# Convolution stage: the grid projections as seven block products for each pair of channel tiles, with the sums on GpSimd and ScalarE

### What is the reference?

```python
z = jnp.matmul(h, w_in).astype(f32)                      # h: tokens x 1024
aq, ak, av, ag, alr, bq, bk, bv, bg, bbeta, bdec, mg = split_cols(z)
...
qkv = jnp.concatenate([bq, bk, bv], axis=-1)             # 1536 channels
qkv = jax.nn.silu(conv_grid(qkv, gdn_conv) if on_grid else conv_seq(qkv, gdn_conv))
bq = l2norm(qkv[..., :GDN_QK].reshape(b, t, GDN_HEADS, GDN_DK)) * (GDN_DK ** -0.5)
bk = l2norm(qkv[..., GDN_QK:2 * GDN_QK].reshape(b, t, GDN_HEADS, GDN_DK))
...
yb = rmsnorm(ob, gdn_onorm).reshape(b, t, GDN_V) * jax.nn.silu(bg)   # bg: 512 channels, grid tokens only
```

### Which lines change?

The grid part of the tiles 2 to 11 and of the four gate tiles is computed in seven pairs of tiles (p = 0 to 6, the last two being gates). Each pair is a 2x2 by 2x2 block product (output channels 128 + 128, inner dimension 512 + 512, tokens 256 + 256) in seven block products of four 256-column matmuls instead of eight such products. GpSimd makes four differences of the tokens once, four sums of weight blocks for each pair, and three sums of results for each convolution pair. Products 1, 6, 5 and 3 accumulate in one PSUM bank, 7 and 4 in a second, 2 in a third; ScalarE copies the state of the bank between two products. Its silu operations stand between these copies, and its copy times the middle tap now reads the finished sum from SBUF. For the gate pairs VectorE makes the sums. Two context tiles stand at the front of the stage.

```diff
+    def sum_of_tokens(g, i):
+        o, x, y = ((T1c, bf_, be_), (T2c, bh_, T1c), (T3c, bh_, bf_), (T4c, bg2_, T2c))[i - 1]
+        g.do.tensor_tensor(o, x, y, ALU.subtract).then_inc(sg, ng("cT", i))
+
+    def sums_for_pair(g, p, *only):
+        w, = weights(g, SLOT_OF[p])
+        a, b, c, d = pair_blocks(w, p)
+        s1, s2, s3, s4_ = SC[p % 2]
+        if p >= 2:
+            g.wait_ge(st, nt["cx", p - 2, 3])
+        for i, o, x, y, op in ((3, s3, a, c, ALU.subtract), (1, s1, c, d, ALU.add), (2, s2, s1, a, ALU.subtract), (4, s4_, b, s2, ALU.subtract)):
+            if not only or i in only:
+                g.do.tensor_tensor(o, x, y, op).then_inc(sg, ng("cS", p, i))
+
...
         ng.mark("at", "ya")
+        for i in (3, 1, 2, 4):
+            sum_of_tokens(g, i)
+            sums_for_pair(g, 0, i)
...
+    CI2 = AR[:, 42675:44211].rearrange("p (b n) -> p b n", b=2)
+    CIN = [CI2, CI]
+    T1c, T2c, T3c, T4c = (AR[:, 44211 + 1024 * i:45235 + 1024 * i].rearrange("p (k n) -> p k n", k=4) for i in range(4))
+    SC = [[x[:, 512 * i:512 * i + 512].rearrange("p (k n) -> p k n", k=4) for i in range(4)]
+          for x in (AR[:, 48307:50355], oB.rearrange("p a n -> p (a n)"))]
+    g1c, p7c, u2c = (AR[:, 50355 + 256 * i:50611 + 256 * i] for i in range(3))
+    assert Cv.b <= 42675 and 50355 + 768 <= TOT - 2048
+    be_, bf_, bg2_, bh_ = (hT[:, 4 * (i // 2):4 * (i // 2) + 4, 256 * (i % 2):256 * (i % 2) + 256] for i in range(4))
+    SLOT_OF, GATE_PAIR = (4, 5, 5, 6, 6, 7, 7), 5
+    IN_BANK = {1: "X", 6: "X", 5: "X", 3: "X", 7: "Y", 4: "Y", 2: "Z"}
+    FIRST_IN = (1, 7, 2)
+    GATE_BANKS = {(5, "X"): 2, (5, "Z"): 3, (5, "Y"): 6, (6, "X"): 0, (6, "Z"): 7, (6, "Y"): 5}
+    AFTER_COPY = {6: "g1", 5: "u2", 4: "p7", 3: "x4"}
+    LEFT_SUM, RIGHT_SUM = {5: 1, 6: 2, 7: 3, 3: 4}, {5: 1, 6: 2, 7: 3, 4: 4}
+
+    def pair_blocks(w, p):
+        c = 0 if p % 2 else 256
+        return [w[:, 4 * (i % 2):4 * (i % 2) + 4, c + 128 * (i // 2):c + 128 * (i // 2) + 128] for i in range(4)]
+
+    def block_product(t, p, what):
+
+        w, = weights(t, SLOT_OF[p])
+        a, b, c, d = pair_blocks(w, p)
+        s1, s2, s3, s4_ = SC[p % 2]
+        if what in LEFT_SUM:
+            t.wait_ge(sg, ng["cS", p, LEFT_SUM[what]])
+        if what in RIGHT_SUM:
+            t.wait_ge(sg, ng["cT", RIGHT_SUM[what]])
+        if what in FIRST_IN:
+            ps.take(t, "cx", p, IN_BANK[what], bank=GATE_BANKS.get((p, IN_BANK[what])))
+        elif what == 3 and p >= GATE_PAIR:
+            t.wait_ge(sv, nv["cx", p, "x4"])
+        else:
+            t.wait_ge(sa, na["cx", p, AFTER_COPY[what]])
+        o = ps["cx", p, IN_BANK[what]]
+        left, right = {1: (a, be_), 2: (b, bg2_), 3: (s4_, bh_), 4: (d, T4c), 5: (s1, T1c), 6: (s2, T2c), 7: (s3, T3c)}[what]
+        for q in range(4):
+            x = mm(t.go, o[:, 0:256], left[:, q, :], right[:, q, :], q == 0 and what in FIRST_IN, q == 3 and what in (2, 3, 4))
+        x.then_inc(st, nt("cx", p, what))
+
+    def context_tile(t, m):
+        w, = weights(t, 4 + m // 4)
+        p = ps.take(t, "conv", m, 0)
+        projT(t, p, w, 128 * (m % 4), 128, 0, 256, ("conv", m, 0))
+
     def conv_t(t):
-        w, = wviews(4)
-        for m in range(12):
-            if m % 4 == 0 and m:
-                w, = weights(t, 4 + m // 4)
-            if m >= 2:
-                p = ps.take(t, "conv", m, 256)
-                projT(t, p, w, 128 * (m % 4), 128, 256, 768, ("conv", m, 256))
-            if m >= 4:
-                p = ps.take(t, "conv", m, 0)
-                projT(t, p, w, 128 * (m % 4), 128, 0, 256, ("conv", m, 0))
-            if m % 4 == 3:
-                nt.mark("weights", 4 + m // 4)
-            if m == 9:
-                for k in range(len(segs)):
-                    t.wait_ge(sg, ng["square", k])
-                    w_ = sqs[k].shape[1]
-                    p = ps.take(t, "l2", k)
-                    mm(t.go, p[:, 0:w_], ones, sqs[k], True, True).then_inc(st, nt("l2", k))
-        w, = weights(t, 7)
-        for h in range(4):
-            if h % 2 == 0:
-                decay_sums(t, h // 2)
-            p = ps.take(t, "bg", h)
-            projT(t, p, w, 128 * h, 128, 256, 768, ("bg", h))
+        for m in (4, 5):
+            context_tile(t, m)
+        for what in (1, 2, 7, 6, 4, 5):
+            block_product(t, 0, what)
+        block_product(t, 1, 1)
+        block_product(t, 0, 3)
+        nt.mark("weights", 4)
+        for p in range(1, GATE_PAIR):
+            for what in (2, 7, 6, 4, 5) if p <= 2 else (1, 2, 7, 6, 4, 5):
+                block_product(t, p, what)
+            if p == 1:
+                block_product(t, 2, 1)
+                block_product(t, 1, 3)
+                continue
+            context_tile(t, 2 + 2 * p)
+            block_product(t, p, 3)
+            context_tile(t, 3 + 2 * p)
+            if p % 2 == 0:
+                nt.mark("weights", SLOT_OF[p])
+        for k in range(len(segs)):
+            t.wait_ge(sg, ng["square", k])
+            w_ = sqs[k].shape[1]
+            p = ps.take(t, "l2", k)
+            mm(t.go, p[:, 0:w_], ones, sqs[k], True, True).then_inc(st, nt("l2", k))
+        decay_sums(t, 0)
+        for what in (1, 2, 7, 6, 4, 5):
+            block_product(t, GATE_PAIR, what)
+        block_product(t, GATE_PAIR + 1, 1)
+        block_product(t, GATE_PAIR, 3)
+        for what in (2, 7, 6, 4, 5):
+            block_product(t, GATE_PAIR + 1, what)
+        decay_sums(t, 1)
+        block_product(t, GATE_PAIR + 1, 3)
         nt.mark("weights", 7)
         nt.mark("at", "conv")
...
-        p = ps["gam",] if c else ps.take(t, "gam")
+        p = ps["gam",] if c else ps.take(t, "gam", bank=1)
...
         def from_psum(m):
-            b = m % 2
             mid = cvec[:, 48 + m:49 + m]
-            for lo, hi in ((256, 768), (0, 256)) if m >= 4 else ((256, 768),):
-                p = ps["conv", m, lo]
-                a.wait_ge(st, nt["conv", m, lo])
-                a.do.activation(CI[:, b, lo:hi], p[:, 0:hi - lo], ACT.Copy, bias=0.0, scale=1.0).then_inc(sa, na())
-                a.do.activation(CO[:, b, lo:hi], p[:, 0:hi - lo], ACT.Copy, bias=0.0, scale=mid).then_inc(sa, na("taps", m))
-                ps.empty(sa, na, "conv", m, lo)
-
-        from_psum(0)
-        for m in range(12):
-            if m < 11:
-                from_psum(m + 1)
+            p = ps["conv", m, 256]
+            a.wait_ge(st, nt["conv", m, 256])
+            a.do.activation(CIN[1][:, m, 256:768], p[:, :], ACT.Copy, bias=0.0, scale=1.0).then_inc(sa, na())
+            a.do.activation(CO[:, m, 256:768], p[:, :], ACT.Copy, bias=0.0, scale=mid).then_inc(sa, na("taps", m))
+            ps.empty(sa, na, "conv", m, 256)
+
+        def copied(p, what, o, *name):
+            a.wait_ge(st, nt["cx", p, what])
+            a.do.activation(o, ps["cx", p, IN_BANK[what]][:, 0:256], ACT.Copy, bias=0.0, scale=1.0).then_inc(sa, na("cx", p, *name))
+
+        def parts(p):
+
+            if 0 < p <= GATE_PAIR:
+                a.wait_ge(sg, ng["cx", p - 1, "C11"])
+            if p > GATE_PAIR:
+                a.wait_ge(sv, nv["cx", p - 1, "C11"])
+            copied(p, 1, g1c, "g1")
+
+        def other_parts(p):
+            if 0 < p <= GATE_PAIR:
+                a.wait_ge(sg, ng["cx", p - 1, "C22"])
+            if p > GATE_PAIR:
+                a.wait_ge(sv, nv["cx", p - 1, "x4"])
+            copied(p, 7, p7c, "p7")
+            copied(p, 6, u2c, "u2")
+
+        def copies(p):
+            m, X = 2 + 2 * p, CIN[p % 2]
+            if p == 0 or p > 2:
+                parts(p)
+            if p:
+                a.wait_ge(sv, nv["conv", m - 3])
+            copied(p, 2, X[:, 0, 256:512], "z")
+            ps.empty(sa, na, "cx", p, "Z")
+            other_parts(p)
+            copied(p, 4, X[:, 1, 256:512], "y")
+            ps.empty(sa, na, "cx", p, "Y")
+            copied(p, 5, X[:, 1, 512:768], "x4")
+            silu(m - 2)
+            if p > 1:
+                context_part(p, 0)
+            if p < 2:
+                parts(p + 1)
+            copied(p, 3, X[:, 0, 512:768], "c12")
+            ps.empty(sa, na, "cx", p, "X")
+            silu(m - 1)
+            if p > 1:
+                middle(p, 0)
+                context_part(p, 1)
+            else:
+                middle(p, 0)
+            middle(p, 1)
+
+        def context_part(p, b):
+            m = 2 + 2 * p + b
+            a.wait_ge(st, nt["conv", m, 0])
+            a.do.activation(CIN[p % 2][:, b, 0:256], ps["conv", m, 0][:, 0:256], ACT.Copy, bias=0.0, scale=1.0).then_inc(sa, na())
+            ps.empty(sa, na, "conv", m, 0)
+
+        def middle(p, b):
+            m = 2 + 2 * p + b
+            lo = 0 if m >= 4 else 256
+            a.wait_ge(sg, ng["cx", p, "C22" if b else "C11"])
+            a.do.activation(CO[:, b, lo:768], CIN[p % 2][:, b, lo:768], ACT.Copy, bias=0.0, scale=cvec[:, 48 + m:49 + m]).then_inc(sa, na("taps", m))
+
+        def silu(m):
```

(81 more changed lines are left out.)

### What does the profiler show before the change?

How to read it: one execution, slowest core, us unless ns; L and a number is a source line. 1 busy time by engine, 2 the same in 40 slices (tenths; PEclk the granted TensorE clock), 3 DMA queues, 4 the chain that set the end, 5 groups by cost and what they waited for, 6 DMA issues and landing times.

```text
span 1305.5 us, 25043 instructions
## 1 busy us (share of the span) xinstructions
PE 1264.2 (97%) x10163; PEld 806.9 (62%) x10163; DVE 701.6 (54%) x1434; ACT 419.0 (32%) x916; POOL 397.7 (30%) x470
## 2 busy tenths in 40 slices
PE   5999999999999999999999999999999999999997
PEld 3454655555656676687445786776645786776653
DVE  4356567847234444574474563455646383455745
ACT  4244213254433322201024112455613212354621
POOL 0100000202234443271442230233761250233671
PEclk9999999999999999999999999999999999999999
DMA  9710112011130100033325315010104415010001
GB/s 318 281 65 1 66 66 81 19 47 65 66 131 3 68 3 4 3 131 128 116 106 130 104 33 194 2 65 16 39 17 91 144 33 194 1 60 7 1 1 65
DMA packets 71538, 96.62 MB, mean 74 GB/s; under 512 B 27640, under 2 KB 35248, under 8 KB 71423
## 3 DMA queue, kind: packets, MB, share of 16 engines
q1 hardware_dynamic: 71050, 94.76, 21.8%
q10 hardware_dynamic: 372, 0.27, 0.1%
HBM read 92.89 MB, written 2.13 MB: 73 GB/s over the span
## 4 chain that ended last, share of the span: by engine, by line
PE 88%; DVE 5%; SPq 2%; ACT 2%; DMA 1%; issue 1%; POOL 0%; DVEq 0%; POOLq 0%; ACTq 0%
PE PS L147 84%; PE PS L2846 3%; DMA AR<-in_w_mod 1%; SPq L187 1%; DVE AR L2952 1%; DMA AR<-in_final_g 1%; ACT AR L3074 1%; SPq L304 0%; DVE AR L2939 0%; DVE AR L866 0%; PE PS L2164 0%; PE PS L1425 0%; DVE AR L2106 0%; SPq L308 0%; ACT AR L3084 0%
## 5 line engine op out<-in xcount | busy, mean ns | idle before, releaser
L147 PE MATMUL PS<-AR 64*64 64x64 f32 (+12 forms) x9526 | 1196.7, 323 | 13.1 <-ACT AR L3084 1.7
L147 PEld LDWEIGHTS PS<-AR 64*64 64x64 f32 (+5 forms) x9526 | 737.1, 152 | 447.0 <-issue 351.0
L3074 ACT ACTIVATE AR<-AR 128x257 f32<-128x257 f32 (+5 forms) x160 | 84.9, 531 | 105.0 <-DVE AR L2952 96.2
L2952 DVE CUSTOM_DVE_ANT_0 AR<-PS,AR 128x257 f32<-128x257 f32 (+5 forms) x160 | 72.2, 452 | 55.6 <-PE PS L147 38.6
L412 POOL TENSOR_TENSOR AR<-AR 128x1 f32<-128x1 f32 (+4 forms) x26 | 21.9, 841 | 257.4 <-DVE AR L407 210.6
L1189 DVE SCALAR_TENSOR_TENSOR AR<-AR 128x441 f32<-128x441 f32 (+2 forms) x96 | 78.6, 819 | 15.7 <-ACT AR L1146 12.0
L3135 POOL TENSOR_SCALAR AR<-AR 128x257 f32<-128x257 f32 (+5 forms) x96 | 53.4, 556 | 80.8 <-DVE AR L2958 75.3
L1612 DVE TENSOR_TENSOR AR<-PS,AR 128x256 f32<-128x256 f32 x60 | 25.5, 425 | 85.7 <-PE PS L147 82.4
L2053 POOL TENSOR_TENSOR AR<-AR 128x512 f32<-128x512 f32 x36 | 49.4, 1372 | 28.7 <-DMA AR<-in_w_o 25.7
L3133 POOL TENSOR_SCALAR AR<-AR 128x128 f32<-128x128 f32 (+3 forms) x64 | 38.9, 608 | 60.8 <-DVE AR L2958 56.9
L2846 PE MATMUL PS<-AR 128*128 128x128 f32 x352 | 48.9, 276 | 8.7 <-DVE AR L2939 3.8
(11 more groups left out here) (264 smaller groups left out, 966.6 us busy)
## 6 DMA issues: line engine op xcount, KB each, us to landing
AR<-in_w_in SPq DMA_DIRECT2D x16, 2048.0 KB, 8.9
AR<-in_w_mod SPq DMA_DIRECT2D x6, 2048.0 KB, 12.8
AR<-in_w_out SPq DMA_DIRECT2D x4, 2048.0 KB, 12.8
AR<-in_x SPq DMA_DIRECT2D x8, 512.0 KB, 5.3
AR<-in_w_in SPq DMA_DIRECT2D x4, 1024.0 KB, 7.4
AR<-in_w_o SPq DMA_DIRECT2D x2, 2048.0 KB, 8.2
AR<-in_w_in SPq DMA_DIRECT2D x2, 1664.0 KB, 8.9
AR<-in_w_in SPq DMA_DIRECT2D x12, 256.0 KB, 4.2
```

The source lines that it names most:

```text
L147: return t.matmul(o, l, r, start=s, stop=p, skip_group_check=True)
L2952: v.do.tensor_tensor_reduce(PB[j % NJP][e][:, 0:nk], ps["s", l, j, e][:, 0:nk], bias_for(qb, kind, 2 * a + e, nk), 1.0, 3e38, ALU.add, ALU ...
L3074: a_.do.activation(P, P, ACT.Exp, bias=mn[:, j % NJS, e:e + 1], scale=-1.0, accum_out=su[:, j % NJS, e:e + 1]).then_inc(sa, na("p", l, j, e))
```

### How long did it take before?

| what | value |
|---|---|
| measured time | 1307.52 us, median of 3 (1307.38 to 1308.31) |
| the profiled execution | 1307.34 us, span in the trace 1305.5 us |
| PE busy | 1264.2 us, 97% of the span, granted clock 0.997 |
| DVE busy | 701.6 us (54%) |
| ACT busy | 419.0 us (32%) |
| POOL busy | 397.7 us (30%) |
| POOL squares L1209, 12 ops | 13.0 us |
| DVE taps L1189, 96 ops | 78.6 us, mean 819 ns |

### What was predicted before the run?

The limit was to pass from TensorE to VectorE sharing with GpSimd: taps end near 331 us (206 + 77 + 48), then 12 and 2.5 us of TensorE work, stage end near 345, 7 us later: 1314 us, 8 in 10 between 1299 and 1325.

### Did it help?

Slower: a run takes 1.3% more time than it did.

The changed kernel took 1325.19 us (median of 4, 1324.93 to 1325.98) against 1307.59 us before: 17.6 us more, ratio 1.0133 with a 95% interval of 1.0122 to 1.0145. The profiled execution took 1325.98 us, its span is 1324.2 us.

The account below looks back on a forecast made before the run.

Parts of the forecast that it names:

- Seven block products of four matmuls fewer: On TensorE: 1.7 us each, 12 us less work; alone this ends the stage near 326 us instead of 338, giving 1295.6 us.
- one resource: VectorE's taps and GpSimd's operations take turns, so their times from 206 us on were added; GpSimd's part was 53 us.
- nine tenths of full exclusion: Share of GpSimd's 53 us counted on top of VectorE's taps in the stage: 48 us.
- The last taps: On VectorE, the last tile's taps end near 331 us: 206 + 77 + 48, including about 3 us of gaps.
- The way in: At the stage's start, from 206 us on, only some 5 us of GpSimd's token differences were counted as left.
- The wait named for the way out: Product 3 of pair 5 waits for a VectorE sum behind the last taps; seven products (12 us) and decay sums (2.5 us) follow.
- The predicted end of 345 us: Stage end on TensorE after the wait for VectorE's sum and the work behind it, 7 us later than before.
- The strongest way to the other side: GpSimd's sums fall mostly into VectorE's idle time; TensorE keeps 6 to 8 of 12 us, about 1300 us; faster had chance 0.29.
- the strongest rival: Theory C of the experiments: ScalarE's queue order alone delays TensorE; shortening weight sums gains at most 5 us; no chance given.

### Why was the prediction wrong: the direction and the shared resource were right, the wait and the clock were not?

The main cause is that GpSimd's new sums and VectorE's taps largely take turns instead of running side by side. The same 96 taps last 95.5 us instead of 78.6, four gate multiplications in front of the stage last 8.8 us instead of 2.9, and TensorE, which had set the pace, waits for what stands behind them and runs on at a lower clock behind each longer wait. With all these sums cut to one column (the products then read plain blocks, so the output is wrong), and the instructions of TensorE and ScalarE left in their number and order, the kernel took 1298.8 us instead of 1325.2, 9.4 us less than the 1308.2 of the kernel before beside it. So the sums cost 26.4 us in the stage that the seven products shortened.

The prediction was 1314 us, with a range of 1299 to 1325; 1325.19 us lies just above it. Its steps:

- Seven block products of four matmuls fewer save TensorE 12 us. This held nearly in full: without the sums TensorE was busy for 125.8 us in the stage instead of 136.9, 11.1 us less, and the kernel took 9.4 us less.
- Taps and GpSimd operations were priced as one resource, at nine tenths of full exclusion. The mechanism is shown twice: with the weight sums of pairs 1 to 6 cut to one column the taps fell to 75.5 us and the time to 1309.5 us; with 24 such operations added to the kernel before, its taps rose to 95.6 us and its time by 10.9 us. The size was too high: those 24 operations take 25 us by themselves and added 17.0 us to the taps, seven tenths. The nine tenths came from 15 taps of 12.56 us, set against 15 medians of 0.685 us; eight taps without GpSimd take 5.8 us, so 15 take 10.9, and the two GpSimd operations of 1.04 us beside them cost 1.65 us.
- The last taps were to end near 331 us; they ended at 332.6. That the sum came out is luck, as its terms were off in both directions. The taps began 6 us late, at 212.3 us. GpSimd lengthened them by about 29 us and not by 48: with their context taps they took 107 us of VectorE's time, and 78 us at the pace without GpSimd (5.8 us for eight taps, 1.0 for two context taps). And VectorE stood for 12 us between tiles, waiting for ScalarE's copies by the middle tap, where some 3 us of gaps were in the sum.
- The way in was missed. I left the differences of the tokens only some 5 us of work, behind 206 us, and did not look at what VectorE does when they start, at 195 us: the multiplications that TensorE's transposes wait for. The transposes began 5.8 us later than in the kernel before, and TensorE's granted clock over the following 6 us was 0.55. Putting these differences behind the multiplications gave only 2.4 us, since they then fell on the first taps, 16 of which took 23.3 us instead of 16.7. In the kernel whose long weight sums of pairs 1 to 6 are gone the late start seems worth more: there the products begin at 210.4 us and the stage ends at 338.6, and with no sums at all they begin at 202.5 and it ends at 327.6. So the two costs don't add up: the taps hide the first as long as they are the limit. The kernel without the long weight sums was not run with the differences moved as well, so this is read from the traces and not shown by a run.
- The wait named for the way out did not occur. I took the last wait to be that of a gate product for VectorE's last sums, which stand behind the last taps, with 14.5 us of work behind it. No matmul waited there. TensorE had been held before that, at the sums of squares for the norms: ScalarE frees their PSUM banks with logarithms that stand behind the silu of tile 9, whose taps ended at 316.8 us, and behind the copies by the middle tap of the tiles 10 and 11. TensorE resumed at 322.4 us and had 32.4 us to go, two decay sums, 14 block products and the rest of the sums of squares. So the last taps, at 332.6 us, did not set the end of the stage, 354.9 us, which lies 22.3 us behind them and not 14.5.
- The clock was not in the sum at all, and this is the term that is missing. The predicted end of 345 us is 326 us for TensorE's work and 19 us of waiting. TensorE stood for 17.0 us, near that amount, though in other places (waits of 5.2, 5.4, 2.0 and 2.5 us and two of about 1 us). But behind the waits its granted clock was 0.53 to 0.58 in four stretches of 4 to 6 us, which cost 9.7 us, nearly all that the seven products save and nearly all of the 9.9 us between the forecast end of the stage and the measured one.
- The strongest way to the other side was that the sums fall mostly into VectorE's idle time. In part they did: the weight and result sums take about 36 us by themselves, and the taps grew by 16.9 us over the kernel before. That was enough to make TensorE wait.

That ScalarE's copies between the products are the cause was the strongest rival. They pass the delay on: the longest wait of TensorE, 5.36 us to 254.4 us, is for a copy that stands behind a silu, which waits for taps. In order and number they were the same in the kernel without sums, and cost one wait of 0.86 us there. Another order of ScalarE's queue with the sums in place was not tried, so what it would save stays open. A direct wait for GpSimd's sums is not the cause either: in the stage no matmul and no ScalarE instruction waited for GpSimd, and the 24 operations added to the kernel before are read by nobody.

The sharing is seen at the end of the stage of the changed kernel, where GpSimd multiplies for 10 us (timeline: start us, us, engine, line):

```profile
340.16 5.34 DVE L1363 SCALAR_TENSOR_TENSOR AR<-AR 128x512 f32<-128x512 f32 x4
345.63 0.42 DVE L1355 TENSOR_TENSOR AR<-PS,AR 128x256 f32<-128x256 f32 x1
...
337.36 10.15 POOL L1390 TENSOR_TENSOR AR<-AR 128x512 f32<-128x512 f32 x8 [22.06 <-ACT AR L1306]
```

The four operations with both inputs in SBUF (L1363) take 1.3 us each. The same ones took 0.69 us in the kernel before, ahead of GpSimd's multiplications (durations in ns, min/median/max, first and last start):

```profile
L1201 DVE SCALAR_TENSOR_TENSOR AR<-AR x4: 692/692/693, 291.9 to 294.3; 128x512 f32<-128x512 f32 x4
```

The sum with one input in PSUM (L1355) keeps its 0.42 us beside a busy GpSimd. The Trainium skill, "SBUF — State Buffer", section "Who interferes with whom", states this rule: a VectorE instruction with two SBUF inputs contends with a GpSimd instruction that reads SBUF, one with at most one SBUF input, outside the 2-port modes, doesn't. This trace agrees, with 1.3 against 0.69 us and 0.42 us unchanged.

### What carries over to other kernels?

A saving on TensorE that is paid with elementwise sums on GpSimd has to be priced against what VectorE does in the same stretch. Where both read two operands from SBUF, most of the GpSimd time comes on top of VectorE's: here a tap of 0.69 us took 1.58 us beside a weight sum that takes 1.04 us alone. Ask first what VectorE is at when each new operation starts, above all ahead of the stage, and list every place where TensorE waits for a result behind the lengthened chain, with the work that is left behind each; the stop that sets the end need not be the last one. Then add the lower clock behind the long stops of TensorE: here some 2 to 3 us behind each of four.

### What did the runs show of the hardware that was not expected?

How far the exclusion goes: GpSimd's operations are lengthened as well as VectorE's, even one that reads a single column. With the sums cut to one column, the first one starts beside the 2048-element multiplication of VectorE and lasts as long as that; a later one, beside nothing, takes 0.19 us (GpSimd's timeline of that kernel, then VectorE's):

```profile
194.91 2.29 POOL L1033 TENSOR_TENSOR AR<-AR 128x1 f32<-128x1 f32 x1
...
200.47 0.19 POOL L1033 TENSOR_TENSOR AR<-AR 128x1 f32<-128x1 f32 x1
```

```profile
194.87 2.29 DVE L1028 TENSOR_TENSOR AR<-AR 128x2048 f32<-128x2048 f32 x1 [3.11 <-POOL AR L412]
```

But it is not the full sum of the two times. Beside weight sums (1.04 us alone) taps of the changed kernel took about 1.58 us, where 0.69 + 1.04 is 1.73. Beside the result sums (0.73 us alone) three taps from 259.5 us on took 1.04 us each, where 0.69 + 0.73 is 1.42.

The clock, too, cost more than expected. The kernel before with 24 operations added to it is the clearest case: where TensorE stands, and in the 7 us behind it, in which it is busy throughout (us, busy us of PE, PEld, DVE, ACT and POOL, granted clock of PE, DMA share, GB/s):

```profile
284.58:293.13 8.55, 0.00 (x1) 0.03 (x1) 5.35 (x4) 2.88 (x4) 7.55 (x6) 0.71 0.00 0
293.13:300.00 6.87, 6.87 (x12) 3.60 (x13) 0.00 (x0) 6.03 (x10) 0.00 (x0) 0.61 0.01 2
```

TensorE ran these 6.87 us at a mean clock of 0.61, so 2.7 us more were lost behind the stop of 8.55 us. The mean of 0.71 in the stop itself costs nothing, as TensorE stood. The two together, 11.2 us, are nearly the 11.7 us by which this stage ends later than before (349.6 against 337.9 us).
